# Recurrence of an HGRN2 and attention trunk: the turns of q and f, levels five to seven and the diagonal in one block, and all of v behind it

## The chip, the cores and the metric

The kernel runs on one core of a Trainium2 chip. The metric is the device time of one execution in microseconds (us); a comparison goes by the median of several runs. TensorE is written PE in the profile, VectorE DVE, ScalarE ACT and GpSimd POOL.

## The reference, cut to what matters

A trunk of two layers works on 2048 prompt tokens and on 64 sample tokens (8 sequences of 8). Each layer projects its input `x` of 1024 columns, feeds an attention branch and a recurrence branch with the result, and maps both through one output projection. Only the recurrence is touched here:

```
def _hgrn2(q, f_logit, i_in, lb, s0):
    log_f = jnp.logaddexp(jnp.log(lbf), jnp.log1p(-lbf) + jax.nn.log_sigmoid(f_logit))
    k = -jnp.expm1(log_f)
    def step(S, blk):
        qc, gc, kc, vc = blk
        G = jnp.cumsum(gc, axis=1)
        decay = jnp.exp(jnp.where(causal, G[:, :, None] - G[:, None, :], NEG_INF))
        A = jnp.einsum('bthd,bshd,btshd->bhts', qc, kc, decay)
        o = jnp.einsum('bhts,bshv->bthv', A, vc) + jnp.einsum('bthd,bhdv->bthv', qc * jnp.exp(G), S)
        S_new = jnp.exp(G_last)[..., None] * S + jnp.einsum(
            'bshd,bshv->bhdv', kc * jnp.exp(G_last[:, None] - G), vc)
```

## The kernel before

Tokens are worked on in tiles of 128; there are 17 (`NT`), the first of which holds the samples. Each of the two layers has three phases, one behind the other: attention, recurrence, output. In the recurrence phase each tile n passes through four engines whose orders are written out by hand, and TensorE's `step(n, ...)` mixes two jobs: it projects the **next** tile (n + 1) onto q, f, g and v, and it does the small matmuls of **this** tile's recurrence.

The projections (`project`, line 1817) are in split precision: for each of the 8 chunks (`KC`) of `x` three matmuls of 128x512 (line 123), so 24 for each of q, f, g and v. `project(n + 1, k, "g", 2, 4)` means chunks 2 and 3 of g, six matmuls.

The matrix A of a tile is built in seven **levels** of halves of 64, 32, 16, 8, 4, 2 and 1 tokens (`LEVELS`); level five is `level(n, 4, ...)`, level six `level(n, 5, ...)`, level seven `level(n, 6, ...)`. Each goes through four engines: VectorE subtracts logarithms (`sub_level`, lines 1680 and 1681), ScalarE takes the exponential (line 1524), GpSimd multiplies it into q and into k (line 1415, two instructions: r_qE and r_kE), and TensorE multiplies the two products (lines 1877 and 1881). The buffers `E`, `qE` and `kE` are double, used in turn by even and odd levels. So GpSimd may write the products of level seven only when TensorE is through with level five, which has the same buffer:

```
i, at = l % 2, passed(n) + l
pool.wait_ge(*S["level_exp"].at(at + 1))
wait(pool, S["level_mm"], at - (1 if l else 0))
```

and TensorE may start a level only when its product is there (`pe.wait_ge(*S["level_prod"].at(at + 1))`, line 1869). Behind the levels stands `diagonal` (line 1889), which writes PSUM tile `M`. `transpose_qf` (lines 1854, 1856) turns q and f of the next tile with four transposes each, out of the copy `zqf` that ScalarE made (line 1489); ScalarE's front of the next tile (`front_log`, line 1501 on) waits for those turns (`qf_ps`) and for the end of g (`z_g`). GpSimd's queue behind the levels holds the two large products kh and qG (lines 1426, 1427) and then the remainder of the split of a later x (line 1406). The end of the step on TensorE is `transpose_kh` (line 1897, waits for kh and qG, and for `near_done` of VectorE), then the output and the update of the state (lines 1907, 1908, 1913).

`step` runs for tiles 1 to 14 in each layer, so 28 times; tile 15 and tile 16 have an order of their own that stays as it is.

Of the kernel before, what the change touches and what calls it, by code (L numbers as in the profile page):

```python
# [28 lines left out]
KC = D // P  # L29
# [61 lines left out]
def wait(eng, signal, value):  # L91

    if not isinstance(value, int) or value > 0:
        eng.wait_ge(*signal.at(value))
# [24 lines left out]
def split_products(pe, out, xh, xl, wh, wl, chunks, first, last):  # L119

    for c in chunks:
        for a, b in ((xh, wh), (xh, wl), (xl, wh)):
            mm = pe.matmul(out, a[:, c, :], b[:, c, :], start=(first and c == chunks[0] and a is xh and b is wh),  # L123
                           stop=(last and c == chunks[-1] and a is xl))
    return mm
# [1121 lines left out]
def recurrence_phase(nc, block, layer, C, dram, S, weights, following, first_part, lead, given, prior):  # L1247
# [4 lines left out]
    with ExitStack() as ctx:  # L1252
        def sb(name, shape, dt=F32):
            return ctx.enter_context(nc.sbuf_tensor(f"r{layer}_" + name, shape, dt))
# [8 lines left out]
        state, u, v = sb("state", [P, GH, DK]), sb("u", [P, GW]), sb("v", [P, GW])  # L1263
# [549 lines left out]
        def _(pe):  # L1813
# [3 lines left out]
            def project(n, k, what, first=0, last=KC):  # L1817

                if first == 0:
                    pe.wait_ge(*S["x_split"].at(n + 1))  # L1820
                    pe.wait_ge(*S["x_high"].at(n + 1))
                    if what == "q" and isinstance(n, int) and n == 1:
                        pe.wait_ge(*S["zqf_sb"].at(1))
                    else:
                        wait(pe, used[what], n)
                c = cols[what]
                mm = split_products(pe, banks[what], xh[k], xl[k], wh[:, :, c], wl[:, :, c],
                                    range(first, last), first == 0, last == KC)
                if last == KC:
                    mm.then_inc(sem[what].sem, 1)  # L1830
# [18 lines left out]
            def transpose_qf(n):  # L1849

                pe.wait_ge(*S["zqf_sb"].at(n + 1))
                to = O if first(n) else banks["q"]
                for g in range(GH):
                    pe.transpose(fT[:, g, :], zqf[:, 1, g * P:(g + 1) * P], C["ident"][:, :])
                for g in range(GH):
                    t = pe.transpose(to[:, g * P:(g + 1) * P], zqf[:, 0, g * P:(g + 1) * P], C["ident"][:, :])
                t.then_inc(S["qf_ps"].sem, 1)

            def transpose_u(n):
                pe.wait_ge(*S["u_done"].at(n + 1))  # L1860
                for g in range(GH):
                    t = pe.transpose(M[:, g * P:(g + 1) * P], u[:, g * P:(g + 1) * P], C["ident"][:, :])
                t.then_inc(S["uT_ps"].sem, 1)

            def level(n, l, h, sample=None):
                i, at, to = l % 2, passed(n) + l, level_bank(l)
                if sample is not None:
                    pe.wait_ge(*S["sd_done"].at(sample + 1))
                pe.wait_ge(*S["level_prod"].at(at + 1))
                if l % 2 == 0:  # L1870
                    wait(pe, S["level_took"], at - (2 if l else 0))
                for g in range(GH):
                    if h >= NEAR:
                        for r in range(0, P, NEAR):
                            block, q = r // (2 * h), slice(r // (2 * h) * h, r // (2 * h) * h + h)
                            if r % (2 * h) < h:
                                mm = pe.matmul(to[r:r + NEAR, g * h:g * h + h],  # L1877
                                               kE[i][:, g * P + r:g * P + r + NEAR], qE[i][:, g, q], start=True, stop=True)
                    else:
                        for r in range(0, P, NEAR):  # L1880
                            mm = pe.matmul(to[r:r + NEAR, g * 16:g * 16 + 16], kE[i][:, g * P + r:g * P + r + NEAR],  # L1881
                                           qE[i][:, g, r // 2:r // 2 + 16], start=True, stop=True)
                mm.then_inc(S["level_mm"].sem, 1)

            def diagonal(n):
                wait(pe, S["uT_out"], n)
                for g in range(GH):
                    for r in range(0, P, NEAR):
                        mm = pe.matmul(M[r:r + NEAR, g * NEAR:(g + 1) * NEAR], kT[:, g, r:r + NEAR], qT[:, g, r:r + NEAR],
                                       start=True, stop=True)  # L1890
                mm.then_inc(S["diag_ps"].sem, 1)

            def transpose_kh(n):
                pe.wait_ge(*S["ends_prod"].at(n + 1))
                pe.wait_ge(*S["near_done"].at(n + 1))
                for g in range(GH):
                    t = pe.transpose(M[:, g * P:(g + 1) * P], kh[:, g, :], C["ident"][:, :])
                t.then_inc(S["khT_ps"].sem, 1)

            def output_and_update(n):  # L1900
                pe.wait_ge(*S["v_copied"].at(n + 1))
                wait(pe, S["state_done"], n)
                wait(pe, S["u_done"], n)
                pe.wait_ge(*S["A_done"].at(n + 1))
                for g in range(GH):
                    c = slice(g * DK, (g + 1) * DK)
                    pe.matmul(O[:, c], A[:, g, :], v[:, c], start=True, stop=False)  # L1907
                    mm = pe.matmul(O[:, c], qG[:, g, :], state[:, g, :], start=False, stop=True)  # L1908
                mm.then_inc(S["o_done"].sem, 1)
                pe.wait_ge(*S["khT_sb"].at(n + 1))  # L1910
                for g in range(GH):
                    c = slice(g * DK, (g + 1) * DK)
                    mm = pe.matmul(M[:, c], khT[:, c], v[:, c], start=True, stop=True)  # L1913
                mm.then_inc(S["update_ps"].sem, 1)
# [3 lines left out]
            def add_sample(n, b):  # L1918

                pe.wait_ge(*S["level_took"].at(passed(n)))  # L1920
                pe.wait_ge(*S["rows_done"].at(b + 1))
                for g in range(GH):
                    c = slice(g * DK, (g + 1) * DK)
                    mm = pe.matmul(LV[1][:, c], rows[:, c], v_dec[:, c], start=True, stop=True)
                mm.then_inc(S["sd_mm"].sem, 1)

            def step(n, k, sample=None):
                second = isinstance(n, int) and n == 1
                later = (n + 1, 1 - k)
                project(*later, "q")  # L1930
                if sample is not None:
                    add_sample(n, sample)
                project(*later, "f", 0, 4)
                level(n, 0, LEVELS[0])
                level(n, 1, LEVELS[1])
                project(*later, "f", 4, KC)
                project(*later, "g", 0, 2)
                transpose_u(n - 1)
                level(n, 2, LEVELS[2], sample)
                level(n, 3, LEVELS[3])  # L1940
                project(*later, "g", 2, 4)
                transpose_qf(n + 1)
                project(*later, "g", 4, 6)
                level(n, 4, LEVELS[4])
                level(n, 5, LEVELS[5])
                project(*later, "g", 6, KC)
                project(*later, "v", 0, 2)
                level(n, 6, LEVELS[6])
                diagonal(n)
                project(*later, "v", 2, KC)  # L1950
                transpose_kh(n)
                if second:
                    pe.wait_ge(*S["zeroed"].at(3))
                output_and_update(n)
# [42 lines left out]
            sample_states(1)  # L1997

            step(1, 1)
            step(2, 0)  # L2000
            for n in range(UPDATES, UPDATES + DEC_BATCH):
                step(n, n % 2, n - UPDATES)
# [4 lines left out]
            later = (n, 0)  # L2007
# [665 lines left out]
```

## Time and profile before

| what | us |
|---|---|
| median of 3 runs | 2615.41 (2612.8 to 2617.02) |
| span of the profiled execution | 2608.4 |
| TensorE busy in it | 2547.7 (98%) |
| VectorE, ScalarE, GpSimd busy | 1675.6, 1053.9, 902.5 |
| chain that ended last: share of TensorE | 83% |

The profile was taken from one execution; the median lies 7.0 us above its span. The page's 40 slices show TensorE at nine tenths or more in nearly all of them. The recurrence phases lie at about 396 to 900 us and 1690 to 2195 us of the span. In the rows below, a matmul's length overlaps the next one's, so distances are taken from start to start.

### The profile page before, as it was taken

To read this page: it belongs to the slowest core of one execution; us is meant where nothing else is said; L and a number is where in the kernel's file an instruction comes from. 1 tells how busy PE (TensorE), PEld (TensorE's weight loads), DVE (VectorE), ACT (ScalarE), POOL (GpSimd) and SP (SyncE) were. 2 spreads that over 40 slices of the span, in tenths; PEclk is the share of its full clock that TensorE was granted. 3 is DMA by queue.
4 is the path that set the end of the run, shared out by engine and by line. 5 is a ranking of instruction groups with operands and counts; after the bars stand their busy time and mean duration, and the time that the engine had idled before them with its cause. 6 is when DMAs were issued, how large, how long until landed. Compare 5 with 4: busy or idle time off the path is not lost.

```text
span 2608.4 us, 55103 instructions
## 1 busy us (share of the span) xinstructions
PE 2547.7 (98%) x20946; PEld 2086.9 (80%) x20946; DVE 1675.6 (64%) x3130; ACT 1053.9 (40%) x2396; POOL 902.5 (35%) x899
## 2 busy tenths in 40 slices
PE   7999989999999999999999999899999999999999
PEld 6788867888888778888878888678888887888887
DVE  5667777777677655555557767766777775455453
ACT  4444455555555411111244444555555553111111
POOL 2222215555555612122112222165555555122121
PEclk9999999999999999999999999999999999999999
DMA  5344541011111845545632544510111018333331
GB/s 177 118 157 147 175 171 51 26 44 48 42 35 35 337 105 121 114 103 121 186 111 98 193 151 135 192 34 30 43 53 38 30 63 328 87 84 95 95 84 61
DMA packets 314498, 281.59 MB, mean 108 GB/s; under 512 B 206400, under 2 KB 259648, under 8 KB 312256
## 3 DMA queue, kind: packets, MB, share of 16 engines
q1 hardware_dynamic: 252976, 271.88, 32.6%
q10 hardware_dynamic: 61360, 7.44, 1.9%
q8 instruction: 116, 1.90, 0.3%
q14 instruction: 46, 0.38, 0.0%
HBM read 176.80 MB, written 89.65 MB: 102 GB/s over the span
## 4 chain that ended last, share of the span: by engine, by line
PE 83%; DVE 5%; DMA 3%; ACT 3%; issue 3%; SPq 1%; POOL 1%; DVEq 0%; ACTq 0%; POOLq 0%
PE r_Z L123 24%; PE a_Z L123 14%; PE o_GT L2367 13%; PE o_MX L2367 11%; PE o_PL L2367 3%; PE r_LV L1881 2%; PE a_SC L1090 1%; DMA dram_mixT<-r_u 1%; PE r_M L1913 1%; PE r_O L1907 1%; PE r_O L1908 1%; PE r_Z L301 1%; PE r_LV L1877 1%; PE r_Z L1844 1%; ACT w_attn_probs L706 1%
## 5 line engine op out<-in xcount | busy, mean ns | idle before, releaser
L123 PE MATMUL r_Z<-w_rec_high,w_rec_xh 128*128 128x512 f32 x960 | 394.5, 411 | 1.8 <-DVE r_kT L1644 0.9
L123 PE MATMUL r_Z<-w_rec_high,w_rec_xl 128*128 128x512 f32 x960 | 375.9, 392 | 0.0
L123 PE MATMUL r_Z<-w_rec_low,w_rec_xh 128*128 128x512 f32 x960 | 374.5, 390 | 0.0
L123 PE MATMUL a_Z<-w_attn_high,w_attn_xh 128*128 128x512 f32 (+1 forms) x816 | 302.8, 371 | 12.6 <-DVE w_attn_low L229 12.6
L123 PE MATMUL a_Z<-w_attn_low,w_attn_xh 128*128 128x512 f32 (+1 forms) x816 | 291.1, 357 | 0.0
L123 PE MATMUL a_Z<-w_attn_high,w_attn_xl 128*128 128x512 f32 (+1 forms) x816 | 290.7, 356 | 0.0
L1524 ACT ACTIVATE r_E<-r_E 128x512 f32<-128x512 f32 x230 | 145.4, 632 | 296.9 <-DVE r_E L1681 294.4
L1415 POOL TENSOR_TENSOR r_qE<-r_qT,r_E 128x256 f32<-128x256 f32 x230 | 182.2, 792 | 210.6 <-ACT r_E L1524 119.1
L123 PEld LDWEIGHTS r_Z<-w_rec_high,w_rec_xl 128*128 128x128 f32 x960 | 180.1, 188 | 39.8
L123 PEld LDWEIGHTS r_Z<-w_rec_high,w_rec_xh 128*128 128x128 f32 x960 | 180.2, 188 | 38.6 <-issue 3.5
L123 PEld LDWEIGHTS r_Z<-w_rec_low,w_rec_xh 128*128 128x128 f32 x960 | 180.7, 188 | 31.8
L2367 PE MATMUL o_GT<-w_out_high,o_hh 128*128 128x512 f32 x512 | 199.5, 390 | 1.9 <-ACT o_th L2228 1.6
L2367 PE MATMUL o_GT<-w_out_high,o_hl 128*128 128x512 f32 x512 | 199.2, 389 | 0.0
L2367 PE MATMUL o_GT<-w_out_low,o_hh 128*128 128x512 f32 x512 | 199.2, 389 | 0.0
L1415 POOL TENSOR_TENSOR r_kE<-r_kT,r_E 128x256 f32<-128x256 f32 x230 | 198.6, 864 | 0.0
L2367 PE MATMUL o_MX<-w_out_high,o_mh 128*128 128x512 f32 x480 | 187.1, 390 | 1.1 <-DVE o_hb L2268 1.1
L123 PEld LDWEIGHTS a_Z<-w_attn_high,w_attn_xh 128*128 128x128 f32 x816 | 155.1, 190 | 40.6 <-issue 20.9
L2367 PE MATMUL o_MX<-w_out_high,o_ml 128*128 128x512 f32 x480 | 186.8, 389 | 0.0
L2367 PE MATMUL o_MX<-w_out_low,o_mh 128*128 128x512 f32 x480 | 186.8, 389 | 0.0
L123 PEld LDWEIGHTS a_Z<-w_attn_high,w_attn_xl 128*128 128x128 f32 x816 | 154.8, 190 | 23.2
L123 PEld LDWEIGHTS a_Z<-w_attn_low,w_attn_xh 128*128 128x128 f32 x816 | 155.4, 190 | 18.8
L1680 DVE TENSOR_TENSOR r_E<-r_G 128x256 f32<-128x256 f32 x230 | 139.7, 607 | 43.0 <-POOL r_kE L1415 41.5
(313 smaller groups left out, 5456.7 us busy)
## 6 DMA issues: line engine op xcount, KB each, us to landing
dram_w_parts<-w_attn_part_high SPq DMA_DIRECT2D x36, 512.0 KB, 2.7
dram_w_parts<-w_attn_part_low SPq DMA_DIRECT2D x36, 512.0 KB, 4.0
w_out_high<-dram_w_parts SPq DMA_DIRECT2D x36, 512.0 KB, 8.4
w_out_low<-dram_w_parts SPq DMA_DIRECT2D x36, 512.0 KB, 10.8
dram_y_all<-o_hb SPq DMA_DIRECT2D x34, 512.0 KB, 3.1
w_attn_xraw<-dram_xT SPq DMA_DIRECT2D x33, 512.0 KB, 4.7
w_rec_whole<-dram_w_in SPq DMA_DIRECT2D x16, 1024.0 KB, 12.6
o_mraw<-dram_mixT SPq DMA_DIRECT2D x32, 512.0 KB, 4.8
```

Source lines behind the costliest of these rows:

```text
L123: mm = pe.matmul(out, a[:, c, :], b[:, c, :], start=(first and c == chunks[0] and a is xh and b is wh), stop=(last and c == chunks[-1] and ...
L301: pe.matmul(self.banks[what], x[:, c, :], w.high[:, c, self.columns[what]], start=(c == 0 and x is self.xh[0]), stop=False)
L706: act.activation(probs[:, h, :], scores[:, h, own], ACT.Exp, bias=nmax[:, h:h + 1], scale=SCALE, accum_out=rowsum[:, h:h + 1])
L1090: mm = pe.matmul(scores[r:r + 64, 4 * s + i, r:r + 192], qT[rows, i, r:r + 64], keys[:, first_key + r:first_key + r + 192], start=True, st ...
L1415: op = pool.tensor_tensor(to, halves(flat(q_or_k), h)[half], halves(E[i][:, :], h)[half], ALU.mult)
L1524: act.activation(E[l % 2][:, :], E[l % 2][:, :], ACT.Exp).then_inc(S["level_exp"].sem, 1)
L1680: dve.tensor_tensor(to1, mid, first, ALU.subtract)
L1844: mm = pe.matmul(banks[what], x[:, c, :], wh[:, c, cols[what]], start=False, stop=(c == KC - 1 and x is xl[k]))
L1877: mm = pe.matmul(to[r:r + NEAR, g * h:g * h + h], kE[i][:, g * P + r:g * P + r + NEAR], qE[i][:, g, q], start=True, stop=True)
L1881: mm = pe.matmul(to[r:r + NEAR, g * 16:g * 16 + 16], kE[i][:, g * P + r:g * P + r + NEAR], qE[i][:, g, r // 2:r // 2 + 16], start=True, st ...
L1907: pe.matmul(O[:, c], A[:, g, :], v[:, c], start=True, stop=False)
L2367: mm = pe.matmul(out[0][:, out[1]], a[:, c, :], w, start=(c == 0 and a is high and b is wh), stop=(c == chunks - 1 and a is low))
```

## The change

TensorE's `step` is reordered; nothing is added or removed, and no other engine's program changes. Chunks 4 to 7 of g move ahead of the turns of q and f; levels five and six follow the turns directly, level seven and the diagonal follow level six directly; and v, of which two chunks stood between levels six and seven, comes whole behind the diagonal.

```
@@ -1938,16 +1938,13 @@
                 transpose_u(n - 1)
                 level(n, 2, LEVELS[2], sample)
                 level(n, 3, LEVELS[3])
-                project(*later, "g", 2, 4)
+                project(*later, "g", 2, KC)
                 transpose_qf(n + 1)
-                project(*later, "g", 4, 6)
                 level(n, 4, LEVELS[4])
                 level(n, 5, LEVELS[5])
-                project(*later, "g", 6, KC)
-                project(*later, "v", 0, 2)
                 level(n, 6, LEVELS[6])
                 diagonal(n)
-                project(*later, "v", 2, KC)
+                project(*later, "v")
                 transpose_kh(n)
```

The first place is on TensorE, from the turns of q and f to level five of a step in the first layer. Before, six projections (two chunks of g) stand between:

```order
L1854 MATMUL r_Z<-ident,r_zqf 128x128 [waits zqf_sb]
L1854 MATMUL r_Z<-ident,r_zqf 128x128 x3
L1856 MATMUL r_Z<-ident,r_zqf 128x128 x4
L123 MATMUL r_Z<-w_rec_high,w_rec_xh 128x512
...
L1881 MATMUL r_LV<-r_qE,r_kE 32x16 [waits level_took,level_prod]
```

The second place is on TensorE too, from level five to the diagonal. Before, with twelve projections between level six (the group that waits for level_prod alone) and level seven:

```order
L1881 MATMUL r_LV<-r_qE,r_kE 32x16 [waits level_took,level_prod]
L1881 MATMUL r_LV<-r_qE,r_kE 32x16 x15
L1881 MATMUL r_LV<-r_qE,r_kE 32x16 [waits level_prod]
L1881 MATMUL r_LV<-r_qE,r_kE 32x16 x15
...
L123 MATMUL r_Z<-w_rec_high,w_rec_xh 128x512 [waits v_copied,x_high,x_split]
...
L1881 MATMUL r_LV<-r_qE,r_kE 32x16 [waits level_took,level_prod]
L1881 MATMUL r_LV<-r_qE,r_kE 32x16 x15
L1889 MATMUL r_M<-r_qT,r_kT 32x32 [waits uT_out]
```

and both places as they stand after the change:

```order
L1854 MATMUL r_Z<-ident,r_zqf 128x128 x3
L1856 MATMUL r_Z<-ident,r_zqf 128x128 x4
L1881 MATMUL r_LV<-r_qE,r_kE 32x16 [waits level_took,level_prod]
L1881 MATMUL r_LV<-r_qE,r_kE 32x16 x15
L1881 MATMUL r_LV<-r_qE,r_kE 32x16 [waits level_prod]
L1881 MATMUL r_LV<-r_qE,r_kE 32x16 x15
L1881 MATMUL r_LV<-r_qE,r_kE 32x16 [waits level_took,level_prod]
L1881 MATMUL r_LV<-r_qE,r_kE 32x16 x15
L1889 MATMUL r_M<-r_qT,r_kT 32x32 [waits uT_out]
L1889 MATMUL r_M<-r_qT,r_kT 32x32 x15
L123 MATMUL r_Z<-w_rec_high,w_rec_xh 128x512 [waits v_copied,x_high,x_split]
```

The three levels now stand without a projection between them; the 18 projections that lay among them have gone to ahead of the turns (12 of g) and to behind the diagonal (6 of v).

## Rows read from the trace of the kernel before

**Rows 1.** The page, part 1: busy time, share of the span, instructions.

```profile
PE 2547.7 (98%) x20946; PEld 2086.9 (80%) x20946; DVE 1675.6 (64%) x3130; ACT 1053.9 (40%) x2396; POOL 902.5 (35%) x899
```

**Rows 2.** Windows: us, busy PE, PEld, DVE, ACT, POOL, PEclk, DMA share, GB/s.

```profile
724.23:754.21 29.98, 29.98 (x364) 24.81 (x362) 21.36 (x50) 17.09 (x35) 17.04 (x19) 1.00 0.12 37
344.00:356.00 12.00, 5.86 (x53) 4.08 (x52) 7.46 (x15) 8.58 (x25) 0.55 (x1) 1.00 1.01 419
356.00:358.00 2.00, 1.70 (x8) 0.89 (x5) 1.71 (x5) 2.00 (x7) 0.00 (x0) 0.50 1.01 418
```

**Rows 3.** Waits of the whole span: us in total, times, longest.

```profile
POOL r_qE L1415 <- PE r_LV L1881: 88.2, 55, 2.4
...
PE r_LV L1881 <- POOL r_kE L1415: 1.4, 4, 0.5
```

**Rows 4.** Timeline of TensorE, one step: start, length, instruction.

```profile
737.61 0.60 PE L1862 MATMUL r_M<-ident,r_u 128*128 128x128 f32 x4
738.14 0.74 PE L1881 MATMUL r_LV<-r_qE,r_kE 128*32 128x16 f32 x64
738.81 0.50 PE L123 MATMUL r_Z<-w_rec_high,w_rec_xh 128*128 128x512 f32 x1
...
740.30 0.60 PE L1854 MATMUL r_Z<-ident,r_zqf 128*128 128x128 f32 x4
740.74 0.60 PE L1856 MATMUL r_Z<-ident,r_zqf 128*128 128x128 f32 x4
741.09 0.48 PE L123 MATMUL r_Z<-w_rec_high,w_rec_xh 128*128 128x512 f32 x1
...
742.66 0.74 PE L1881 MATMUL r_LV<-r_qE,r_kE 128*32 128x16 f32 x64
743.33 0.50 PE L123 MATMUL r_Z<-w_rec_high,w_rec_xh 128*128 128x512 f32 x1
...
746.27 0.45 PE L1881 MATMUL r_LV<-r_qE,r_kE 128*32 128x16 f32 x32
...
746.95 0.51 PE L123 MATMUL r_Z<-w_rec_high,w_rec_xh 128*128 128x512 f32 x1
...
751.15 0.60 PE L1897 MATMUL r_M<-ident,r_kh 128*128 128x128 f32 x4
...
754.18 0.48 PE L123 MATMUL r_Z<-w_rec_high,w_rec_xh 128*128 128x512 f32 x1
```

**Rows 5.** Timeline of GpSimd, the same step, from the end of product six.

```profile
740.97 1.04 POOL L1415 TENSOR_TENSOR r_kE<-r_kT,r_E 128x256 f32<-128x256 f32 x1
743.29 0.86 POOL L1415 TENSOR_TENSOR r_qE<-r_qT,r_E 128x256 f32<-128x256 f32 x1 [1.29 <-PE r_LV L1881]
744.11 0.86 POOL L1415 TENSOR_TENSOR r_kE<-r_kT,r_E 128x256 f32<-128x256 f32 x1
744.92 1.30 POOL L1426 TENSOR_TENSOR r_kh<-r_kh,r_kT 128x512 f32<-128x512 f32 x1
746.16 1.29 POOL L1427 TENSOR_TENSOR r_qG<-r_qG,r_qT 128x512 f32<-128x512 f32 x1
```

**Rows 6.** Timelines of GpSimd and TensorE in tile 1: a level that waits.

```profile
424.76 0.90 POOL L1415 TENSOR_TENSOR r_kE<-r_kT,r_E 128x256 f32<-128x256 f32 x1
...
425.72 0.45 PE L1877 MATMUL r_LV<-r_qE,r_kE 128*32 128x32 f32 x16 [0.43 <-POOL r_kE L1415]
```

**Rows 7.** Timelines of both in tile 16: levels five and six, product, level seven.

```profile
892.95 0.74 PE L1881 MATMUL r_LV<-r_qE,r_kE 128*32 128x16 f32 x64
...
894.39 0.85 POOL L1415 TENSOR_TENSOR r_kE<-r_kT,r_E 128x256 f32<-128x256 f32 x1
...
895.30 0.45 PE L1881 MATMUL r_LV<-r_qE,r_kE 128*32 128x16 f32 x32
```

**Rows 8.** Timeline of ScalarE, the same step: the copy of q's turns.

```profile
748.14 0.58 ACT L1508 ACTIVATE r_qT<-r_Z 128x512 f32<-128x512 f32 x1
```

**Rows 9.** One tile's instructions, the product r_kE: ns min/median/max, first and last start.

```profile
L1415 POOL TENSOR_TENSOR r_kE<-r_kT,r_E x230: 722/851/1193, 403.1 to 2188.0; 128x256 f32<-128x256 f32 x115
```

More of the change, by code:

```diff
@@ L1940, in step @@
                 level(n, 3, LEVELS[3])
-                project(*later, "g", 2, 4)
+                project(*later, "g", 2, KC)
                 transpose_qf(n + 1)
-                project(*later, "g", 4, 6)
                 level(n, 4, LEVELS[4])
                 level(n, 5, LEVELS[5])
-                project(*later, "g", 6, KC)
-                project(*later, "v", 0, 2)
                 level(n, 6, LEVELS[6])
                 diagonal(n)
-                project(*later, "v", 2, KC)
+                project(*later, "v")
                 transpose_kh(n)
```

## The prediction

> **What bounds the kernel now.** I read the page's busy shares first: TensorE is busy 98% of the span, the next engine 64% [rows 1]. Then the window of one step of the recurrence: TensorE is busy for all of its 29.98 us, at the full granted clock of 2.4 GHz [rows 2]. So in the steps that the change touches the end is set by TensorE's own queue, and the change can act in two ways alone: it makes the queue's instructions run closer together, or it puts a wait in where there is none. The table of waits shows which wait is near. GpSimd waited 88.2 us in 55 pieces for TensorE's level matmuls, while at levels three to seven (line 1881) TensorE waited for GpSimd's products 1.4 us in the whole span [rows 3]. The two engines hand the levels to and fro through two buffers, and so far it was always GpSimd that stood. The timelines of one step then give the distances [rows 4, 5].
>
> **The chain through the levels.** The product of level seven goes to the buffer that level five reads. On GpSimd it starts at 743.29, and the row says that it came 1.29 us idle, until TensorE's level [rows 5]. Levels five and six began on TensorE at 742.66 [rows 4]; so 0.63 us from the start of level five to the start of product seven. The two multiplications last until 744.11 + 0.86 = 744.97, 1.68 us. Level seven starts on TensorE at 746.27, with 1.30 us to spare. Those are covered by twelve projections, 743.33 to 746.27 = 2.94 us [rows 4]. Levels five and six themselves take 743.33 - 742.66 = 0.67 us. The change takes the twelve projections away from between six and seven. Level seven can't come earlier than 0.63 + 1.68 us behind the start of level five, plus what a waiting TensorE needs to start. That is 0.06 us: in tile 1 the product ends at 424.76 + 0.90 = 425.66 and TensorE, which stood for it, starts at 425.72 [rows 6]. Sum 2.37 us. Tile 16, where six projections stand in that place, has 895.30 - 892.95 = 2.35 us, its product ending at 895.24 [rows 7]: the same chain at its full length, just met. So behind level six TensorE will stand for 2.37 - 0.67 = 1.70 us in each step.
>
> **The step written anew, from 738.81 on.** 18 projections in one run took 746.95 to 751.15 = 4.20 us, six took 738.81 to 740.30 = 1.49 us; twelve more cost 2.71 us, six more 1.36 us [rows 4].
> - g, chunks 2 to 7, 18 projections: 738.81 + 4.20 = 743.01 (before, the turns began at 740.30).
> - Turns of q and f: 0.44 us from the first four to the second [rows 4], and from four transposes to the level behind them 0.53 us, as with the turns of u, 737.61 to 738.14 [rows 4]. Level five starts at 743.98. Its product was done long before, and product six ends at 740.97 + 1.04 = 742.01 [rows 5], so neither level five nor six waits.
> - Product seven starts at 743.98 + 0.63 = 744.61, ends at 746.29; level seven starts at 746.35, 0.08 us **later** than before, though twelve projections' worth of distance has gone.
> - Level seven and the diagonal as before, 746.95 - 746.27 = 0.68 us: v begins at 747.03.
> - v, 24 projections instead of 18: 4.20 + 1.36 = 5.56 us, to 752.59, where the turns of kh stood at 751.15.
>
> The step is 1.44 us longer. The wait of 1.70 us is partly paid by the places where TensorE changed between long and short matmuls and no longer does: 1.70 - 1.44 = 0.26 us.
>
> **What else the move touches, at nothing.** The products kh and qG queue behind product seven on GpSimd. They took from 744.97 to 746.16 + 1.29 = 747.45, 2.48 us [rows 5], and now end near 746.29 + 2.48 = 748.77. TensorE asks for them at 752.59, so v covers them with 3.8 us; without that cover each us would cost 28. ScalarE copies the turned q when qG is done: 748.77 where it was 748.14 [rows 8], and the gathering of A behind it is 0.6 us later, against a TensorE that comes 1.44 us later for it. The turns of q and f come 2.7 us later (743.01 for 740.30), but ScalarE's front waits for the end of g as well. That was the later of the two, six projections behind 743.33, so at 743.33 + 1.49 = 744.82; now g ends ahead of the turns, and these are through by 743.98. The front may start earlier, not later. The next step's levels get all of this as spare time, and since TensorE has no idle time in a step [rows 2] there is none to win back. The last projections of v end at the same distance from the copy of v as before. DMAs aren't moved: no engine but TensorE has another order, and SyncE's loads hang on signals that come 1.44 us a step later with 29.98 us a step to hide in.
>
> **The sum.** 14 steps in each of two layers: 28 x 1.44 = 40.3 us. Against the profiled execution: 2608.4 + 40.3 = 2648.7 us of span; the median of the runs lies 7.0 us above that execution's span, so 2615.4 + 40.3 = 2655.7 us.
>
> **Bounds.** What the trace of before doesn't show is how long product seven takes in its new surroundings. The fastest product was 0.72 us [rows 9], its own rows have 0.86 [rows 5]: two at 0.72 give 1.44 instead of 1.71 us, so 0.27 less in each step, 28 x 1.17 = 33 us. At the other end, the rows have 1.04 us for product six [rows 5]; two like it are 2 x 0.18 = 0.36 more, 28 x 1.80 = 50 us. I take 0.86: it is that very instruction, and VectorE's small copies fall beside it as before. The bounds give 2648.2 and 2665.8; with the spread of the medians of some 2 us, 2646 to 2668.
>
> **The rivals.**
> - **No new wait, and a gain.** If level seven's product were hidden, the 0.26 us of each step would be all: 28 x 0.26 = 7.3 us, 2608.1. For it speaks that GpSimd is busy in only 17.04 of 29.98 us [rows 2]. Against it, that this idle time lies before the product and is a wait for TensorE [rows 5]. It is decided at 1.44 us: from there on a product that ends earlier makes the step shorter than before, and at 1.70 us the gain is whole; its wait on level five forbids both. Chance 0.04, and 0.03 for something between, within 0.2%.
> - **The clock falls.** A wait is put in each step, and TensorE's clock can go down to 1.2 GHz. In the trace it did so once TensorE had been busy for 5.86 of 12 us: the next 2 us have a granted clock of 0.50 [rows 2]. At half the clock a stretch of 2 to 4 us does 1 to 2 us less work; 1.5 us in each step would be 28 x 1.5 = 42 us more, 2698. Against it: here TensorE would stand 1.70 of 31.4 us and be dense around it, and the 12 us with half their time idle were themselves still granted 1.00 [rows 2]. Chance 0.03. The Trainium skill, TensorE: Matmul & The Clock Gate, section Why this matters for your kernels, warns of idle gaps between bursts of matmuls in the middle of a kernel since they bring the engine back to half rate; by that rule the question is only whether 1.70 us is such a gap, and the trace shows a fall only behind a stretch of many gaps.
> - **A second wait behind the first.** kh and qG, now 1.32 us later on GpSimd, could become what TensorE meets at the turns of kh. It decides from 3.8 us of slip, and 1 us beyond would give 28 us more, 2684. Nothing in the queue has that length; chance 0.02.
> - **The change doesn't do what it says.** The order shows the three levels of 16 matmuls each in a row, in the step's every copy; no chance is kept for it.
>
> **How the numbers follow.** The forecast, one wait of 1.70 us for the product of level seven in each of 28 steps, has 0.88: 2656 us. A measurement of this kernel tells about 0.2% (5 us) from no change. Faster by more 0.04, within it 0.03, slower by more 0.88 + 0.03 + 0.02 = 0.93. The range 2646 to 2668 leaves out the rivals (0.12) and little else.
>
> **What would show it.** In the table of waits of the changed kernel, TensorE's r_LV of line 1881 waits for GpSimd's r_kE, 28 times more than before, about 1.5 to 1.7 us each, some 45 us in sum; GpSimd's waits for TensorE's levels stay. In a step's timeline: level five 5.2 us behind the first of the 18 projections of g, level seven 2.37 us behind level five, 24 projections behind the diagonal, the step 31.4 us long, the granted clock 1.00. The prediction is wrong if level seven follows six with no gap, if the product runs at other than 1.7 us, or if there is another wait in the step.

## Result, and the profile after

| | median, us | runs | lowest to highest |
|---|---|---|---|
| before | 2615.12 | 4 | 2612.8 to 2617.02 |
| after | 2656.73 | 4 | 2656.44 to 2658.39 |

The changed kernel takes 1.016 [1.0148, 1.0172] of the time before: 41.6 us more. The forecast was 2656.0 (2646 to 2668), slower. The profiled execution of after took 2658.39 us with a span of 2656.6.

The page's first part, which answers to [rows 1], shows TensorE with about the same busy time and a longer span, so what was added is time in which it stands:

```profile
PE 2553.1 (96%) x20946; PEld 2100.7 (79%) x20946; DVE 1700.4 (64%) x3130; ACT 1058.6 (40%) x2396; POOL 901.9 (34%) x899
```

Its waits of the whole span say at what (us in total, times, longest); they answer to [rows 3]:

```profile
PE r_LV L1881 <- POOL r_kE L1415: 46.2, 32, 1.9
...
POOL r_qE L1415 <- PE r_LV L1881: 149.7, 62, 2.9
```

TensorE's wait for GpSimd's product went from 1.4 us in 4 pieces to 46.2 us in 32: 28 pieces and 44.8 us more, one in each changed step. It is now the largest wait that TensorE has. GpSimd's own wait for TensorE's levels has not gone either; it grew from 88.2 to 149.7 us. Both engines stand, in turn.

The timeline of TensorE in the same step as [rows 4] (start, length, instruction, and in brackets the idle time before it and who ended it):

```profile
741.58 0.48 PE L123 MATMUL r_Z<-w_rec_high,w_rec_xh 128*128 128x512 f32 x1
...
755.53 0.74 PE L1881 MATMUL r_LV<-r_qE,r_kE 128*32 128x16 f32 x64
756.20 0.50 PE L123 MATMUL r_Z<-w_rec_high,w_rec_xh 128*128 128x512 f32 x1
...
760.44 0.60 PE L1854 MATMUL r_Z<-ident,r_zqf 128*128 128x128 f32 x4
760.87 0.60 PE L1856 MATMUL r_Z<-ident,r_zqf 128*128 128x128 f32 x4
761.40 0.74 PE L1881 MATMUL r_LV<-r_qE,r_kE 128*32 128x16 f32 x64
763.73 0.45 PE L1881 MATMUL r_LV<-r_qE,r_kE 128*32 128x16 f32 x32 [1.59 <-POOL r_kE L1415]
764.00 0.48 PE L1889 MATMUL r_M<-r_qT,r_kT 128*32 128x32 f32 x32
764.41 0.50 PE L123 MATMUL r_Z<-w_rec_high,w_rec_xh 128*128 128x512 f32 x1
...
769.99 0.60 PE L1897 MATMUL r_M<-ident,r_kh 128*128 128x128 f32 x4
...
773.02 0.48 PE L123 MATMUL r_Z<-w_rec_high,w_rec_xh 128*128 128x512 f32 x1
```

and that of GpSimd beside it, which answers to [rows 5]:

```profile
762.03 0.84 POOL L1415 TENSOR_TENSOR r_qE<-r_qT,r_E 128x256 f32<-128x256 f32 x1 [2.65 <-PE r_LV L1881]
762.83 0.84 POOL L1415 TENSOR_TENSOR r_kE<-r_kT,r_E 128x256 f32<-128x256 f32 x1
763.63 1.29 POOL L1426 TENSOR_TENSOR r_kh<-r_kh,r_kT 128x512 f32<-128x512 f32 x1
764.88 1.30 POOL L1427 TENSOR_TENSOR r_qG<-r_qG,r_qT 128x512 f32<-128x512 f32 x1
```

This is the chain of the prediction with all its links in view. Level five starts at 761.40. The product of level seven starts 0.63 us later, since it writes the buffer that level five reads. Its second half ends at 762.83 + 0.84 = 763.67, and level seven starts 0.06 us behind that, at 763.73. From level five to level seven it is 2.33 us; the step takes 773.02 - 741.58 = 31.44 us.

From turns of kh to turns of kh the steps measure, before and after: the first one of the first layer 32.75 and 34.16 us, those of tiles 3 to 10 about 30.9 and 32.35, those of tiles 2 and 11 to 14 30.0 and 31.44. Of the 28, 24 are 1.4 to 1.5 us longer. Tile 2 of the second layer is 1.73 us longer, with the longest wait of all (1.89 us), and three are 3.0 to 3.1 us longer. One of these begins behind the wait at 534.92. The timeline of TensorE there:

```profile
534.92 0.44 PE L1881 MATMUL r_LV<-r_qE,r_kE 128*32 128x16 f32 x32 [1.59 <-POOL r_kE L1415]
535.20 0.48 PE L1889 MATMUL r_M<-r_qT,r_kT 128*32 128x32 f32 x32
535.60 0.62 PE L123 MATMUL r_Z<-w_rec_high,w_rec_xh 128*128 128x512 f32 x1
536.01 0.63 PE L123 MATMUL r_Z<-w_rec_low,w_rec_xh 128*128 128x512 f32 x1
536.44 0.63 PE L123 MATMUL r_Z<-w_rec_high,w_rec_xl 128*128 128x512 f32 x1
...
539.36 0.40 PE L123 MATMUL r_Z<-w_rec_high,w_rec_xh 128*128 128x512 f32 x1
539.59 0.40 PE L123 MATMUL r_Z<-w_rec_low,w_rec_xh 128*128 128x512 f32 x1
```

and windows of the same stretch, with columns as in [rows 2] (the granted clock is the third from the end), the last line being the step with level seven at 763.73:

```profile
536.00:538.00 2.00, 2.00 (x6) 1.61 (x5) 1.75 (x3) 0.62 (x2) 2.00 (x3) 0.50 0.06 12
538.00:540.00 2.00, 2.00 (x7) 1.59 (x7) 2.00 (x7) 1.08 (x4) 1.68 (x1) 0.69 0.00 0
...
735.00:766.45 31.45, 29.86 (x362) 24.99 (x361) 22.07 (x51) 17.38 (x36) 17.54 (x20) 1.00 0.11 35
```

Behind this wait the projections start 0.43 us apart instead of 0.23 until 539.00: the granted clock was 0.50, TensorE's lower level of 1.2 GHz. Some eight matmuls lost 0.2 us each, 1.6 us in all.

Together the 28 steps take 905.5 us from turns to turns, and 860.2 before: 45.2 us more, which is 28 x 1.44 = 40.3 and three times 1.6. The spans differ by 48.2 us; the other 3 us lie between the two recurrence phases, in code that the change leaves alone.

### The profile page after: what moved, and what is told of

It reads as the page before. It is cut to its first block and busy times, and to the rows that moved or that the text cites. A ratio compares the mean times of both kernels' runs of the same rounds, so it can differ in the third digit from the quotient of the medians.

```text
span 2656.6 us, 55103 instructions
## 1 busy us (share of the span) xinstructions
PE 2553.1 (96%) x20946; PEld 2100.7 (79%) x20946; DVE 1700.4 (64%) x3130; ACT 1058.6 (40%) x2396; POOL 901.9 (34%) x899
## 5 line engine op out<-in xcount | busy, mean ns | idle before, releaser
L1415 POOL TENSOR_TENSOR r_qE<-r_qT,r_E 128x256 f32<-128x256 f32 x230 | 181.6, 790 | 277.8 <-PE r_LV L1881 149.7
```

Source lines behind the costliest of these rows:

```text
L1415: op = pool.tensor_tensor(to, halves(flat(q_or_k), h)[half], halves(E[i][:, :], h)[half], ALU.mult)
```

## The experiments

Each edit is shown against the changed kernel, unless it says otherwise. The kernel before was timed along with each group: 2612.65 (e1 to e4), 2613.45 (e5 to e8) and 2615.11 us (e9, e10).

### Which part of the move costs: e1 and e2

The change moves two things: g ahead of the turns, and v out of the gap between levels six and seven. e1 keeps g whole ahead of the turns but puts four chunks of v back between six and seven:

```
                 level(n, 4, LEVELS[4])
                 level(n, 5, LEVELS[5])
+                project(*later, "v", 0, 4)
                 level(n, 6, LEVELS[6])
                 diagonal(n)
-                project(*later, "v")
+                project(*later, "v", 4, KC)
```

> Half of the change: all of g ahead of the turns and levels five and six behind them, but four chunks of v (12 projections) stay between levels six and seven. Theory (the wait is for the product of level seven, which starts 0.63 us behind level five and is 1.7 us long): 2.94 us of projections cover it, no new wait in the steps; the step is 30.0 us as before, the time within 2 us of before (2614). Rival (the later turns of q and f make ScalarE's front late): some 1.4 us in each of 28 steps, 2655.

Measured: 2614.0 us, 1.0004 [0.9995, 1.0013] of before; no wait for r_kE in a changed step, steps of 30.0 us (30.9 in tiles 3 to 10). Turns of q and f that come 2.7 us later cost nothing.

e2 leaves the turns where they were and does the other part alone:

```
-                project(*later, "g", 2, KC)
+                project(*later, "g", 2, 4)
                 transpose_qf(n + 1)
+                project(*later, "g", 4, KC)
                 level(n, 4, LEVELS[4])
```

> The other half: the turns of q and f stay where they were (behind chunks 2 and 3 of g), the rest of g comes ahead of level five, levels five to seven and the diagonal are one block, all of v behind. Theory: TensorE stands 1.6 to 1.7 us for the product of level seven in each of 28 steps, the step is 1.48 us longer than before, the time 2656, as with the whole change. Rival (the turns are the cause): 2615.

Measured: 2657.27 us, 1.017 [1.0157, 1.0184]. The wait is there in each step and as long, and the step takes 31.42 us:

```profile
PE r_LV L1881 <- POOL r_kE L1415: 46.3, 32, 1.9
```

So the whole loss belongs to the empty place between levels six and seven. As in the changed kernel (**after**), a few steps are longer by another 1.6 us: here two of 28.

### How much has to stand between: e5 and e6

One chunk of v (three projections) or two (six) go back ahead of level seven; e6 has 2 where e5 has 1:

```
                 level(n, 5, LEVELS[5])
+                project(*later, "v", 0, 1)
                 level(n, 6, LEVELS[6])
                 diagonal(n)
-                project(*later, "v")
+                project(*later, "v", 1, KC)
```

> The changed order, but one chunk of v (3 projections) between levels six and seven. Theory: level seven still starts 2.35 us behind level five, so three projections (0.68 us) go into the wait and come off the rest of v; wait about 0.8 us, step 30.8 us, time 28 x 0.78 = 22 us over before, 2635. Clock: with waits this short no step shows the 1.6 us that a fall of the granted clock costs; if falls come regardless of the wait's length, 2637 or more.

> The changed order with two chunks of v (6 projections) between levels six and seven, as tile 16 has it. Theory: level seven again 2.35 us behind level five, now with no wait or one under 0.1 us; step 30.1 us, time 2615 (within 3 us of before). Rival (two chunks aren't enough cover, the wait stays): 2625 or more.

Measured: e5 2638.62 us, 1.0096 [1.0079, 1.0113], step 30.8 us; e6 2615.84 us, 1.0006 [0.9997, 1.0016], step 30.11 us and no wait in the table. The waits of e5:

```profile
PE r_LV L1881 <- POOL r_kE L1415: 21.6, 32, 1.0
```

and its timeline of TensorE in one step:

```profile
752.01 0.74 PE L1881 MATMUL r_LV<-r_qE,r_kE 128*32 128x16 f32 x64
752.68 0.50 PE L123 MATMUL r_Z<-w_rec_high,w_rec_xh 128*128 128x512 f32 x1
753.02 0.39 PE L123 MATMUL r_Z<-w_rec_low,w_rec_xh 128*128 128x512 f32 x1
753.25 0.40 PE L123 MATMUL r_Z<-w_rec_high,w_rec_xl 128*128 128x512 f32 x1
754.36 0.44 PE L1881 MATMUL r_LV<-r_qE,r_kE 128*32 128x16 f32 x32 [0.71 <-POOL r_kE L1415]
```

Level seven starts 2.35 us behind level five here too, with three projections inside or with none: the distance is set by GpSimd's chain, and what TensorE does within it is free. Six projections fill it but for 0.11 us. In e6 level five starts at 746.41, and TensorE goes on:

```profile
748.34 0.40 PE L123 MATMUL r_Z<-w_rec_high,w_rec_xl 128*128 128x512 f32 x1
748.77 0.45 PE L1881 MATMUL r_LV<-r_qE,r_kE 128*32 128x16 f32 x32
```

That is 2.36 us behind level five, and 0.43 us behind the last projection, where in e1, with twelve projections in the place, it is 0.32; the step is 0.11 us longer than before (30.11 for 30.00). The clock doesn't fall in e5's steps; 28 x 0.8 = 22 us of its 25.2 lie in them.

### Is it the buffer: e3

If the wait is there because product seven must let level five finish with the common buffer, a third buffer must take it away with TensorE's order left as it is. In e3 level seven's products go to two other tiles that are free at this time, so its wait moves from level five to level four (TensorE reads level seven from there; that part of the edit isn't shown):

```
+        def third(n, l):
+            return l == 6 and not (isinstance(n, int) and n >= NT - 2)
...
-                wait(pool, S["level_mm"], at - (1 if l else 0))
-                for q_or_k, to, half in ((qT, qE[i][:, :, :].rearrange("p g (n t) -> p (g n) t", t=h), 1),
-                                         (kT, halves(kE[i][:, :], h)[0], 0)):
+                wait(pool, S["level_mm"], at - (2 if third(n, l) else 1 if l else 0))
+                qto, kto = (rows[:, 0:256].rearrange("p (g t) -> p g t", g=GH), khT) if third(n, l) else (qE[i], kE[i])
+                for q_or_k, to, half in ((qT, qto[:, :, :].rearrange("p g (n t) -> p (g n) t", t=h), 1),
+                                         (kT, halves(kto[:, :], h)[0], 0)):
```

> The changed kernel, but the products of level seven go to memory of their own (the tiles khT and rows, free at that time), for tiles 1 to 15, so GpSimd no longer waits for level five on TensorE. Theory (the double buffer is what makes the chain): product seven may start when ScalarE's exponential of level seven is there, about 1.0 us ahead of level five, and end with level six; the wait falls from 1.6 to about 0.1 us, the step from 31.44 to some 29.8 us, the time to 2609 to 2611, a little under before, with the places saved where long and short matmuls change. Rival (GpSimd's or ScalarE's own pace sets level seven, not the buffer): the wait stays above 1 us and the time above 2645.

Measured: 2608.9 us in 11 runs, 0.9985 [0.9976, 0.9994] of before, steps of 29.84 us. The timeline of GpSimd and TensorE in one step:

```profile
742.50 0.85 POOL L1420 TENSOR_TENSOR r_rows<-r_qT,r_E 128x256 f32<-128x256 f32 x1 [1.03 <-ACT r_E L1529]
743.31 0.85 POOL L1420 TENSOR_TENSOR r_khT<-r_kT,r_E 128x256 f32<-128x256 f32 x1
...
743.49 0.74 PE L1887 MATMUL r_LV<-r_qE,r_kE 128*32 128x16 f32 x64
...
744.22 0.45 PE L1887 MATMUL r_LV<-r_rows,r_khT 128*32 128x16 f32 x32
```

The product now waits for ScalarE's exponential and is under way before level five has even begun, and level seven follows level five by 0.73 us instead of 2.33. The table of waits has none for r_kE in a changed step, but a short one is left: the product ends at 743.31 + 0.85 = 744.16 and level seven starts 0.06 us behind it, while two levels alone take 0.67 us. The order of the change is then a little **faster** than before: 3.75 us of the medians or 0.13 us a step, and 0.16 us by the steps of the two profiled executions. The third buffer was not tried in the old order; that the gain is the order's is argued from [rows 2], where TensorE has no wait in the step that a buffer could take away.

### Is it the length of the product: e4 and e8

e4 adds to the changed kernel one more multiplication of 128x256 ahead of product seven, whose result nobody reads:

```
                 for q_or_k, to, half in ((qT, ...
                 ...
+                    if l == 6 and half == 1 and not (isinstance(n, int) and n >= NT - 2):
+                        pool.tensor_tensor(rows[:, 0:256], flat(qT)[:, 1::2], E[0][:, 1::2], ALU.mult)
```

e8 adds the same multiplication to the kernel **before**.

> The changed kernel with the first multiplication of level seven done twice on GpSimd (the extra one to a scratch tile, its result unused), tiles 1 to 14. Theory (TensorE waits for exactly this chain): each of the 28 waits grows by the 0.80 us of one multiplication, to 2.4 us; 28 x 0.80 = 22 us more, 2679. Rival (something else, such as the diagonal or the turns, also holds TensorE to nearly the same moment): under 10 us more. If long waits bring the granted clock down, more steps than in the changed kernel show a clock under 1.00, and the time is above 2681.

> The order of before, with the doubled first multiplication of level seven that cost 100 us over before in the changed order. Theory: product seven had 1.30 us to spare under twelve projections, 0.80 us more stays covered; no wait at level seven, time within 3 us of before (2613). Rival (the extra multiplication costs by itself, by contention or by making kh and qG late): 2630 or more.

Measured: e8 2612.51 us, 1.0 [0.999, 1.0009], no wait in the steps. In the old order the product may take half as long again for nothing: level seven starts 0.50 us behind its end, what is left of the 1.30 us to spare:

```profile
744.36 0.85 POOL L1417 TENSOR_TENSOR r_kE<-r_kT,r_E 128x256 f32<-128x256 f32 x1
...
745.71 0.45 PE L1883 MATMUL r_LV<-r_qE,r_kE 128*32 128x16 f32 x32
```

The extra instruction beside the others costs nothing by itself. In the new order the same instruction costs at least its own length. In e4 the wait grew from 1.59 to 2.39 us:

```profile
PE r_LV L1883 <- POOL r_kE L1417: 68.2, 32, 2.4
```

and a step without anything else takes 32.23 us, 0.80 more than after, as expected. But the kernel took 2713.7 us, 1.0383 [1.0363, 1.0404], 35 us over the expectation of 2679. 25 of the 28 steps are 1.4 to 1.6 us longer than 32.23 (33.14 in tiles 3 to 10), four of them by 2.8. Behind the wait before 612.54 the windows are:

```profile
609.00:613.00 4.00, 1.61 (x123) 1.34 (x123) 0.53 (x2) 3.70 (x5) 2.95 (x4) 1.00 0.00 0
613.00:616.00 3.00, 3.00 (x39) 2.42 (x29) 2.62 (x7) 0.99 (x3) 3.00 (x3) 0.60 0.02 5
616.00:619.00 3.00, 3.00 (x12) 2.37 (x11) 3.00 (x9) 0.72 (x3) 1.31 (x1) 0.83 0.20 45
```

The clock is granted in full while TensorE stands, and is 0.60 on average from 613.00 to 616.00, behind the wait. The falling clock, a rival that the prediction gave 0.03, makes some 35 of the 57 us by which this kernel is slower than after; the longer wait makes the other 22. The next three runs ask when it comes.

### When the clock falls: e7, e9, e10

e7 puts in half as much, a multiplication of 128x128:

```
+                    if l == 6 and half == 1 and not (isinstance(n, int) and n >= NT - 2):
+                        pool.tensor_tensor(rows[:, 0:128], flat(qT)[:, 1:256:2], E[0][:, 1:256:2], ALU.mult)
```

e9 has e7's multiplication and e2's order, so eight transposes no longer stand just ahead of levels five and six. e10 has e6's order, so six projections run between level six and the wait, and three extra multiplications (two of 128x256, one of 128x128) to make it wait about 2.1 us all the same.

> The changed kernel with an extra multiplication of 128x128 on GpSimd ahead of product seven (half the size of the extra one before, its result unused), tiles 1 to 14. The wait grows by some 0.4 us to 2.0 us: 28 x 0.4 = 11 us, 2668, if the clock falls as seldom as in the changed kernel (3 of 28 steps). If the share of steps with a fall rises with the length of the wait (3 of 28 at 1.59 us, nearly all at 2.39 us), some 10 to 20 steps have one at 1.6 us each, and the time is 2680 to 2697.

> The half of the change in which the turns of q and f stay at their old place (twelve projections ahead of level five), with the extra 128x128 multiplication on GpSimd ahead of product seven (its result unused): a wait of 2.06 us as in the changed order with that extra, but no transposes close ahead of it. If the length of the wait alone brings the clock down: a fall of 1.4 to 1.6 us in 22 to 27 of 28 steps, as there (24), time 2700. If the turns ahead of the levels matter too: fewer than 15 steps with a fall, under 2690.

> Changed order with two chunks of v between levels six and seven (no wait so far), and GpSimd made 2.07 us later ahead of product seven by two extra multiplications of 128x256 and one of 128x128 (results unused), so that TensorE stands 2.0 us between six projections and level seven. No fall of the clock: step 30.1 + 2.0 = 32.1 us, 28 x 2.07 = 58 us over the 2616 of that order, 2674. If a wait of this length brings the clock down wherever it stands: falls in 22 to 27 steps, 2707 to 2716. If the small matmuls right ahead of it are needed too: few falls, 2674 to 2685.

| run | wait in a step, us | steps with a fallen clock, of 28 | mean granted clock | median, us | ratio to before |
|---|---|---|---|---|---|
| e5 | 0.71 | 0 | 0.994 | 2638.62 | 1.0096 [1.0079, 1.0113] |
| after | 1.59 | 3 | 0.993 | 2656.73 | 1.016 [1.0148, 1.0172] |
| e2 | 1.59 | 2 | 0.993 | 2657.27 | 1.017 [1.0157, 1.0184] |
| e7 | 2.06 | 24 | 0.977 | 2700.73 | 1.0328 [1.0311, 1.0345] |
| e9 | 2.06 | 22 | 0.981 | 2698.71 | 1.0325 [1.0308, 1.0343] |
| e10 | 2.11 | 22 | 0.981 | 2705.55 | 1.0342 [1.0325, 1.036] |
| e4 | 2.39 | 25 | 0.978 | 2713.7 | 1.0383 [1.0363, 1.0404] |

The falls are counted in the one profiled execution of each kernel, by the distance of the steps, and the granted clock agrees. Two windows of e7, behind the wait that ended at 505.19, show one:

```profile
506.00:508.00 2.00, 2.00 (x23) 1.60 (x13) 1.79 (x4) 0.35 (x1) 2.00 (x3) 0.50 0.00 0
508.00:510.00 2.00, 2.00 (x9) 1.61 (x8) 2.00 (x6) 1.36 (x5) 1.96 (x1) 0.82 0.00 0
```

Neither taking the transposes away (e9) nor putting six projections between the levels and the wait (e10) changes the count much: 24, 22 and 22 of 28 at 2.06 to 2.11 us. e9 came out as its first branch says; e10 had the falls of its second branch and a time 1.5 us under it. What the runs vary and the count follows is the length of the wait. It can't be all that decides: the waits of a kernel are equal to 0.02 us in nearly every step, and in after three of them brought the clock down and 25 did not. No run varies the time at which an equal wait comes, so what else decides is open. e7 had more falls than the 10 to 20 that were expected, and 2700.73 us lies above the 2680 to 2697. Half a microsecond more of waiting than in after made the kernel 44 us slower: 28 x 0.5 = 14 for the wait itself, and some 30 for 21 more falls at 1.4 us.

## Why the prediction came out, point by point

**The queue that sets the end.** Right: TensorE's busy time hardly changed, and the loss is time in which it stands.

**The chain to level seven.** Right in each link. 0.63 us to the start of the product, 1.64 instead of 1.68 for its two halves (0.84 instead of 0.86 each), 0.06 to TensorE's start: 2.33 against 2.37 us, so 1.66 of standing by the distances, for 1.70. The table of waits says 1.59 since it counts from the modelled end of level six. e3 takes the chain away with a buffer and all but 0.06 us of the wait goes; e4 and e7 lengthen one link and the wait grows by as much.

**The step.** 31.44 us, +1.44 as predicted; level five 5.20 us behind the first of the 18 projections of g, 24 projections of v 5.58 us for 5.56. The credit for fewer changes between long and short matmuls comes out at 1.66 - 1.44 = 0.22 us for 0.26 by these distances. The chain is 0.04 us shorter than worked out. The projections make up for it: 5.20 us instead of 5.17 from the first of them to level five, and the 0.02 us more of v. So the step comes out right, with wait and credit each 0.04 us too large. e3 bears the 0.22 out: its step of 29.84 us is 0.16 shorter than before, and the other 0.06 us are the wait that is left in it.

**What was costed at nothing.** Right. kh and qG end at 764.88 + 1.30 = 766.18 and are asked for at 769.99, the 3.8 us of cover as worked out. The late turns: e1 shows that they cost nothing.

**The clock.** This step failed in part. It said that the granted clock would stay at 1.00; in 3 of 28 steps it fell to 0.50, at 1.6 us each, 4.8 us. It argued from one stretch of many gaps, while the rows had no isolated wait of this length to show. At 1.59 us the error is small; at 2.06 us the rival would have come true in most steps (e7: 24 of 28, at 1.3 to 1.6 us each, for which the prediction's 1.5 us was a fair price). The Trainium skill (TensorE: Matmul & The Clock Gate, Why this matters for your kernels) warns that idle gaps between bursts in mid-kernel bring the half rate back, and speaks there of longer gaps than the waits here, so by it 1.70 us would have been safe. e4, e7, e9 and e10 show the effect at 2.06 to 2.39 us and after at 1.59 us in 3 of 28 steps; where page and runs differ, the runs decide.

**The sum.** 28 x 1.44 = 40.3 us stands against 41.6 in the medians and 45.2 in the steps of the two profiled executions. The base was mis-read, without much effect: "the median lies 7.0 us above that execution's span" holds, but only about 2 us of it lie around the span (2658.39 and 2656.6 in after), and the rest is that the profiled execution of before was a quick one in a spread of 2609 to 2618. A median that agrees to 0.7 us is therefore closer than these runs can tell, and in part luck: the falls of the clock had no place in the sum, and the steps of the profiled executions alone differ by 4.9 us more than the 40.3. What the profile bears out is the 1.44 us of the step.

**The other rivals.** A gain from no new wait: the product still starts 0.63 us behind level five and TensorE stands for it, and e3 is the kernel in which the gain comes, with 2608.9 us for 2608.1. The second wait at the turns of kh didn't come.

## What to carry to other kernels

Two engines that hand work to and fro through two buffers have a chain of fixed length from the third item back to the first; whatever the bounding engine does inside that length is free, and what is taken out below it is paid in full (here some 0.65 us a step for each three projections, from six to three and from three to none). Read the length from the trace (release, product, start of the consumer; here 2.35 us), keep at least that much other work in the place (six projections did but for 0.11 us, three didn't), or break the chain with a third buffer, and only then tidy the order.

A wait of the bounding engine can cost more than its length: price it at both clocks (here the first falls came with waits of 1.59 us), and look in each step for falls. The mean granted clock does not show three of them: it is 0.993 in after and also in e6, whose steps have none.

## What the runs showed of the hardware that was not expected

- An isolated wait of TensorE in otherwise dense work brought its clock to 1.2 GHz for the matmuls right behind it: in none of 28 steps at 0.71 us, in 2 or 3 at 1.59, in 22 to 24 at 2.06 to 2.11, in 25 at 2.39. In after's stretch the projections that start from 535.60 to 539.00 ran at the half clock though TensorE was busy without a break, and a fall cost 1.3 to 1.6 us in nearly all steps (2.8 in four of e4). What decides beside the length of the wait is open, the time at which it comes and the short matmuls of the levels ahead of it included.
- TensorE starts 0.06 us behind the end of GpSimd's product in each kernel in which it stood for it.
